# A ring of 17 weight tiles in order of use, 30 experts written out, and a last expert with its own slots and sums in PSUM

**Trace summary.** The page is one execution under the profiler, slowest core; times in us unless marked ns, Lnnn a source line. Parts: engine busy times, 40 slices in busy tenths (PEclk is TensorE's granted clock), DMA queues, the critical chain, the costliest instruction groups (busy, mean ns, idle before and its releaser), DMA issues.

```text
span 1256.2 us, 15025 instructions
## 1 busy us (share of the span) xinstructions
PE 1167.1 (93%) x5436; PEld 528.8 (42%) x5436; DVE 413.4 (33%) x689; ACT 223.8 (18%) x336; POOL 8.7 (1%) x17
## 2 busy tenths in 40 slices
PE   6999999999999999999999999999999999999997
PEld 4887777876333333333333333333333333323232
DVE  5664556764323222222222222222222222222222
ACT  3444546442010000010000001100000000000001
POOL 0100000000000000000000000000000000000000
PEclk9999999999999999999999999999999999999999
DMA  8553444589699999999999999999999999999996
GB/s 303 190 192 134 149 156 134 188 326 417 282 401 417 418 417 417 417 417 417 418 418 418 418 418 418 418 417 418 418 418 418 418 418 418 417 418 418 417 418 254
DMA packets 95412, 452.35 MB, mean 360 GB/s; under 512 B 7296, under 2 KB 7328, under 8 KB 62560
## 3 DMA queue, kind: packets, MB, share of 16 engines
q1 hardware_dynamic: 93936, 447.77, 88.5%
q0 software_dynamic: 784, 2.38, 0.6%
q10 hardware_dynamic: 672, 1.92, 0.5%
HBM read 450.99 MB, written 1.05 MB: 360 GB/s over the span
## 4 chain that ended last, share of the span: by engine, by line
PE 34%; SPq 33%; DMA 25%; issue 4%; DVE 2%; ACT 2%; DVEq 0%; ACTq 0%
DMA raw<-in_w_mlp 23%; SPq L459 16%; SPq L468 15%; PE PS L1307 9%; PE PS L1132 5%; PE PS L1133 5%; PE PS L1134 5%; PE PS L1316 3%; DMA hi_raw<-in_w_mlp 2%; PE PS L1149 1%; PE PS L1128 1%; PE PS L1285 1%; SPq L482 1%; ACT mix_hi L558 1%; PE PS L1333 1%
## 5 line engine op out<-in xcount | busy, mean ns | idle before, releaser
L1307 PE MATMUL PS<-merge_raw,XG 128*64 128x512 f32 x1240 | 273.1, 595 | 0.0
L1307 PE MATMUL PS<-raw,XG 128*64 128x512 f32 x768 | 182.5, 602 | 31.3 <-DMA raw<-in_w_mlp 28.2
L1316 PE MATMUL PS<-hi_raw,AT 128*64 128x512 f32 x768 | 181.7, 599 | 30.9 <-DMA hi_raw<-in_w_mlp 30.8
L1307 PEld LDWEIGHTS PS<-merge_raw,XG 128*64 128x64 f32 x1240 | 86.0, 137 | 182.0 <-issue 174.8
L1050 DVE TENSOR_SCALAR hT<-PS 128x512 f32<-128x512 f32 x32 | 22.1, 692 | 386.1 <-PE PS L1307 386.1
L697 ACT ACTIVATE hT<-hT 128x512 f32<-128x512 f32 x32 | 20.2, 630 | 590.3 <-DVE hT L1050 590.3
L1307 PEld LDWEIGHTS PS<-raw,XG 128*64 128x64 f32 x768 | 48.4, 136 | 164.3 <-DMA raw<-in_w_mlp 97.7
L1316 PEld LDWEIGHTS PS<-hi_raw,AT 128*64 128x64 f32 x768 | 49.1, 136 | 158.0 <-DMA hi_raw<-in_w_mlp 92.6
L743 DVE TENSOR_TENSOR rest<-raw,mix_hi 128x2048 fp32r<-128x2048 f32 x38 | 86.9, 2291 | 57.8 <-ACT mix_hi L558 57.6
L983 DVE COPY XG<-PS 128x512 f32<-128x512 f32 x33 | 22.8, 691 | 249.8 <-PE PS L1292 249.8
L990 DVE TENSOR_TENSOR X<-X,PS 128x512 f32<-128x512 f32 x128 | 79.4, 682 | 62.5 <-PE PS L1333 62.5
(11 more groups left out here) (241 smaller groups left out, 869.6 us busy)
## 6 DMA issues: line engine op xcount, KB each, us to landing
merge_raw<-in_w_mlp SPq DMA_DIRECT2D x155, 1024.0 KB, 19.3
raw<-in_w_mlp SPq DMA_DIRECT2D x128, 1024.0 KB, 23.9
hi_raw<-in_w_mlp SPq DMA_DIRECT2D x96, 1024.0 KB, 24.8
raw<-in_w_in SPq DMA_DIRECT2D x26, 1024.0 KB, 4.9
raw<-in_w_mem_kv SPq DMA_DIRECT2D x4, 1024.0 KB, 4.9
raw<-in_w_out SPq DMA_DIRECT2D x4, 1024.0 KB, 4.9
raw<-in_w_br_moba SPq DMA_DIRECT2D x2, 1024.0 KB, 5.0
raw<-in_w_br_ret SPq DMA_DIRECT2D x2, 1024.0 KB, 5.0
```

What stands on the lines that cost most here:

```text
L1307: mm = pe.matmul(PS[h * SL:(h + 1) * SL, n * 512:(n + 1) * 512], XG[:, u, :], tile[:, h * D + n * 512:h * D + (n + 1) * 512], start=False, ...
L1316: mm = pe.matmul(banks[2][n * SL:(n + 1) * SL, :], AT[:, 2 * v + c, :], tile[:, c * D + n * 512:c * D + (n + 1) * 512], start=(v == 0 and ...
```

**Old kernel.**

| | before |
|---|---|
| time, median of 3 runs | 1260.94 us (1258.55 to 1261.08) |
| the profiled execution: time | 1257.99 us |
| its span | 1256.2 us |
| TensorE (PE) busy | 1167.1 us (93%) |
| VectorE (DVE) busy | 413.4 us (33%) |
| ScalarE (ACT) busy | 223.8 us (18%) |
| data moved | 452.35 MB, mean 360 GB/s |
| rate of the queues, 420 to 1200 us | 417 to 418 GB/s |
| first loads of expert weights issued | 261.83 us |
| first up product | 302.55 us |

**Computes.**

```python
def moe_ffn(x, g_ffn, w_router, b_router, w_mlp1, b_mlp1, w_mlp2, b_mlp2):
    xt = rms_norm(x, g_ffn).reshape(N, D)
    logits = (xt @ w_router + b_router).astype(jnp.float32)
    top_v, top_e = lax.top_k(logits, TOP_K)                   # 4 of 32
    wts = jax.nn.softmax(top_v, axis=-1).astype(x.dtype)
    ...                                                       # tokens grouped by expert
    def expert_block(args):
        xblk, e = args
        hdn = xblk @ w_mlp1[e] + b_mlp1[e]                    # 1024 -> 2048
        x_glu = jnp.minimum(hdn[:, ::2], SWIGLU_LIMIT)
        x_lin = jnp.clip(hdn[:, 1::2], -SWIGLU_LIMIT, SWIGLU_LIMIT)
        act = x_glu * jax.nn.sigmoid(SWIGLU_ALPHA * x_glu) * (x_lin + 1.0)
        return act @ w_mlp2[e] + b_mlp2[e]                    # 1024 -> 1024
    ...                                                       # weighted sum per token, added to x
```

**Change tried.** The 17 slots become one ring, filled in the order in which TensorE uses the tiles: load n goes into slot n modulo 17 and waits for the use of load n-17. As 17 and 12 don't divide each other, the slot of a tile differs from item to item, so 30 items are written out in the programs of TensorE and of the sync engine; only items beyond 30 and before the last run in a loop. ScalarE and VectorE keep their loops, up to the last item. The last item is taken out of the loop: its down tiles have slots of their own in the ring, the last in two halves with a semaphore each; its scatter matrix, activations and rows have tiles of their own. The residual X is put into PSUM by a product with the identity, the rows of the last two items are summed onto it there, and ScalarE and VectorE copy the sums out and store them from two queues. The order of the first 17 slots is that of before. The diff, cut:

```diff
+LOOPED = NE - 2
+LOADS = [("up", 0, u) for u in range(W1U)]
+for _j in range(1, LOOPED + 1):
+    LOADS += [("up", _j, u) for u in range(W1U)] + [("down", _j - 1, v) for v in range(W2U)]
+SLOTS_N = 17
+LAST_BANK = {(0, 0): 4, (0, 1): 3, (1, 0): 7, (1, 1): 5}
+SLOT = {load: n % SLOTS_N for n, load in enumerate(LOADS)}
+USE = {load: n // SLOTS_N for n, load in enumerate(LOADS)}
+LAST_DOWN = [(len(LOADS) + v) % SLOTS_N for v in range(W2U)]
+assert not set(LAST_DOWN) & {SLOT[load] for load in LOADS[-IU:]}
...
-        ring = [merge_raw[3]] + merge_raw[0:3] + [merge_raw[4]] + raw + hi_raw
...
-        sb("b2_and_alibi", [P, 2048 + 1536 - 128 - 3 * 256])
+        ends = sb("b2_and_alibi", [P, 2048 + 1536 - 128 - 3 * 256])
+        SS2 = ends[:, 0:256].rearrange("p (t s) -> p t s", t=TT)
+        STL = ends[:, 256:768]
+        AT2 = ends[:, 768:1280].rearrange("p (k s) -> p k s", s=SL)
+        Y2 = ends[:, 1280:1792]
         low_raw = sb("low_raw", [P, 2048])
-        early = gate_raw + [prob_raw, low_raw, mT[:, :, :].rearrange("p k s -> p (k s)")]
+        ring = [merge_raw[3]] + merge_raw[0:3] + [merge_raw[4]] + gate_raw + [prob_raw] + raw + hi_raw
+        ring += [low_raw, mT[:, :, :].rearrange("p k s -> p (k s)")]
...
-        def weight_tile(j, u):
-
-            if isinstance(j, int) and j == 1 and u < len(early):
-                return early[u], early_in[u], 16
-            return ring[u], ring_in[u], 16 * (j + 1 if isinstance(j, int) and j < 2 or u >= len(early) else j)
+        def weight_tile(kind, j, u):
+
+            if isinstance(j, int):
+                load = (kind, j, u)
+                return ring[SLOT[load]], ring_in[SLOT[load]], 16 * (USE[load] + 1)
+            load = (kind, LOOPED if kind == "up" else LOOPED - 1, u)
+            return ring[SLOT[load]], ring_in[SLOT[load]], 16 * j + 16 * (USE[load] + 1 - load[1])
+
+        def last_down_tile(v):
+            n = len(LOADS) + v
+            return ring[LAST_DOWN[v]], ring_in[LAST_DOWN[v]], 16 * (n // SLOTS_N + 1)
...
+            def mixer_left(slot):
+
+                if slot == 0:
                     sp.wait_ge(silu_done, 2)
-                elif u <= 3:
+                elif slot <= 3:
                     sp.wait_ge(unit_used, UNITS_DONE[GI["out0"] - 1])
-                elif u == 4:
+                elif slot <= 6:
                     sp.wait_ge(y_done, 4)
-                elif u <= 8:
-                    sp.wait_ge(unit_used, N_MIX - MIX_RING + (u - 5) + 1)
-                else:
-                    sp.wait_ge(unit_used, max(m for m in SPLIT_UNITS if HI_SLOT[SPLIT_UNITS.index(m)] == u - 9) + 1)
-
-            def early_left(u):
-
-                if u <= 1:
-                    sp.wait_ge(y_done, 4)
-                elif u == 2:
+                elif slot == 7:
                     sp.wait_ge(b1l, 1)
-                elif u == 3:
+                elif slot <= 11:
+                    sp.wait_ge(unit_used, N_MIX - MIX_RING + (slot - 8) + 1)
+                elif slot <= 14:
+                    sp.wait_ge(unit_used, max(m for m in SPLIT_UNITS if HI_SLOT[SPLIT_UNITS.index(m)] == slot - 12) + 1)
+                elif slot == 15:
                     sp.wait_ge(unit_used, N_MIX)
                 else:
                     sp.wait_ge(logits_done, TT)
 
-            w1, w2 = a["w_mlp1"][0], a["w_mlp2"][0]
-
-            def load_w1(j, e, units=range(W1U)):
-                for u in units:
-                    if isinstance(j, int) and j == 0:
-                        mixer_left(u)
-                    elif isinstance(j, int) and j == 1 and u < len(early):
-                        early_left(u)
-                    elif isinstance(j, int) and j == 2 and u < len(early):
-                        sp.wait_ge(up_used, u + 1)
+            def slot_free(n):
+
+                if n < SLOTS_N:
+                    mixer_left(n)
+                else:
+                    kind, j, u = LOADS[n - SLOTS_N]
+                    if kind == "up":
+                        sp.wait_ge(up_used, W1U * j + u + 1)
                     else:
-                        sp.wait_ge(up_used, W1U * (j - 1) + u + 1)
-                    tile, landed, _ = weight_tile(j, u)
-                    sp.dma_start(tile[:, :], w1[e, u * P:(u + 1) * P, :].rearrange("e p n -> p (e n)")).then_inc(landed, 16)
-
-            def load_w2(j, e):
-                for v in range(W2U):
-                    if isinstance(j, int) and j == 0:
-                        mixer_left(W1U + v)
-                    else:
-                        sp.wait_ge(down_used, W2U * (j - 1) + v + 1)
-                    tile, landed, _ = weight_tile(j, W1U + v)
-                    sp.dma_start(tile[:, :].rearrange("p (k n) -> p k n", k=2),
-                                 w2[e, 2 * v * P:(2 * v + 2) * P, :].rearrange("e (k p) n -> p (e k) n", p=P)).then_inc(landed, 16)
-
-            first, second, third = slice(0, 1), slice(1, 2), slice(2, 3)
-            load_w1(0, first, range(5))
-            load_w1(1, second, range(3))
-            load_w1(0, first, range(5, W1U))
-            load_w2(0, first)
-            load_w1(1, second, range(3, len(early)))
-            load_w1(2, third, range(len(early)))
-            load_w1(1, second, range(len(early), W1U))
-            load_w1(2, third, range(len(early), W1U))
-            load_w2(1, second)
+                        sp.wait_ge(down_used, W2U * j + u + 1)
+
+            def load_w1(e, u, tile, landed):
+                sp.dma_start(tile[:, :], w1[e, u * P:(u + 1) * P, :].rearrange("e p n -> p (e n)")).then_inc(landed, 16)
+
+            def load_w2(e, v, tile, landed):
+                sp.dma_start(tile[:, :].rearrange("p (k n) -> p k n", k=2),
+                             w2[e, 2 * v * P:(2 * v + 2) * P, :].rearrange("e (k p) n -> p (e k) n", p=P)).then_inc(landed, 16)
+
+            for n, (kind, j, u) in enumerate(LOADS[:-IU]):
+                slot_free(n)
+                tile, landed, _ = weight_tile(kind, j, u)
+                if kind == "up":
+                    load_w1(slice(j, j + 1), u, tile, landed)
+                else:
+                    load_w2(slice(j, j + 1), u, tile, landed)
+
             def expert(j):
                 return bass.ds(sp.value_load(items[0:1, bass.ds(j, 1)], min_val=0, max_val=NE - 1), 1)
 
+            def load_item(j):
+                e = expert(j)
+                for u in range(W1U):
+                    sp.wait_ge(up_used, W1U * (j - 1) + u + 1)
+                    tile, landed, _ = weight_tile("up", j, u)
+                    load_w1(e, u, tile, landed)
+                e = expert(j - 1)
+                for v in range(W2U):
+                    sp.wait_ge(down_used, W2U * (j - 2) + v + 1)
+                    tile, landed, _ = weight_tile("down", j - 1, v)
+                    load_w2(e, v, tile, landed)
+
             late_in_sbuf(sp, ("tab",))
             n_items = number_of_items(sp)
-            with sp.Fori(3, n_items) as j:
-                load_w1(j, expert(j))
-                load_w2(j - 1, expert(j - 1))
-            load_w2(n_items - 1, expert(n_items - 1))
-            for i, (n, t) in enumerate([(n, t) for t in range(TT) for n in range(2)]):
-                sp.wait_ge(sc_add, 4 * (n_items - 1) + (i + 1))
-                sp.dma_start(out[0, t * P:(t + 1) * P, 512 * n:512 * n + 512], X[:, t, 512 * n:512 * n + 512]).then_inc(out_dma, 16)
+            with sp.Fori(LOOPED, n_items) as j:
+                load_item(j)
+            e = expert(n_items - 1)
+            for v in range(W2U):
+                kind, j, u = LOADS[len(LOADS) + v - SLOTS_N]
+                sp.wait_ge(*((up_used, W1U * j + u + 1) if kind == "up" else (down_used, W2U * j + u + 1)))
+                tile, landed, _ = last_down_tile(v)
+                if v < W2U - 1:
+                    load_w2(e, v, tile, landed)
+                else:
+                    for c, half_in in enumerate((landed, last_half)):
+                        rows = (2 * v + c) * P
+                        sp.dma_start(tile[:, c * D:(c + 1) * D], w2[e, rows:rows + P, :].rearrange("e p n -> p (e n)")).then_inc(half_in, 16)
+            for t in range(TT):
+                sp.wait_ge(end_dve, t + 1)
+                sp.dma_start(out[0, t * P:(t + 1) * P, 512:D], X[:, t, 512:D]).then_inc(out_dma, 16)
             sp.wait_ge(out_dma, 16 * 4)
...
-            with act.Fori(2, n_items) as j:
+            with act.Fori(2, n_items - 1) as j:
                 body(j)
-            scatter_matrix(n_items - 1)
-            output_rows(n_items - 1)
+            j = n_items - 1
+            act.wait_ge(swi, 4 * j + 1)
+            act.activation(sig, glu, ACT.Sigmoid, scale=ALPHA).then_inc(sgm, 1)
+            act.wait_ge(st_pe, j)
+            act.activation(STL, banks[6], ACT.Copy).then_inc(st_act, 1)
+            act.wait_ge(tr_pe, j + 1)
+            act.activation(AT2.rearrange("p (h c) s -> p h c s", h=2),
```

(136 more changed lines are left out.)

**Estimate beforehand.** The prediction took weight loads to bound the kernel from the first expert on: 1261 - 8 (idle queue) - 6 (tail) + 2 (longer code), about 1249 us, range 1244 to 1266, with chances 0.60 faster, 0.14 within 0.2%, 0.26 slower.

**Effect.** Change in run time: -0.74%.

| | before | after |
|---|---|---|
| time, median | 1261.01 us (1258.55 to 1261.36, 4 runs) | 1251.01 us (1250.09 to 1252.45, 4 runs) |
| ratio of the times, 95% interval | | 0.9926 [0.9909, 0.9943] |
| the profiled execution: time, span | 1257.99, 1256.2 us | 1252.45, 1250.6 us |
| TensorE busy | 1167.1 us | 1167.3 us |
| instruction packets (q8) | 14, 0.23 MB | 43, 0.70 MB |

The change is faster by 10.0 us, between 7.2 and 11.5 us by the interval. The two profiled executions differ by only 5.6 us: the one of before was faster than all four runs of its kernel in the table, the one of after was the slowest of its own, and its mixer, which the change doesn't touch, was 2 us later at the first load.

The account below looks back on a forecast made before the run.

Parts of the forecast that it names:

- the loads bound the kernel: From the first expert on, weight loads bound: an expert's twelve tiles cost 30.1 us, TensorE needs 26.6 us.
- writing the experts out gains nothing by itself: Experts' code: writing it out gives nothing by itself; only idle time of the queue and the tail can be saved.
- the ring removes the idle time of the queue: Load queue during the second expert: rests about 10 us in the old slot order; order of use saves 8 us.
- The cost of the longer code: TensorE's code: 28 more bodies add about 0.47 MB of instruction packets; spread over 16 engines, 1 to 2 us.
- The strongest way to the other side: All instruction packets on one DMA engine, 18 us for 0.47 MB: time 1265 us; chance of slower overall 0.26.
- the end: After the last load: TensorE done 2.5 us behind instead of 7.2, copies and two store queues another 1: some 6 us.

**Why the forecast of 1249 us came out near 1251 us.**

The forecast was 1249 us; the change took the kernel from 1261.0 to 1251.0 us. The main cause of the gain is the ring: slots and loads in the order of use. In the old order the load queue stopped while the second expert's products ran, because one load waited 18.1 us for a tile that TensorE had yet to use; the ring of 17 lets it go on. One kernel had TensorE's experts written out and the old order of slots, another had the ring too (and with it the sync engine's loads written out), and both had the old end: they took 1265.2 and 1253.3 us, 11.9 us apart. The traces show 9 to 10 us of it as idle queue that is gone: measured by the bytes missing against 418 GB/s from 325 to 350 us, 11.2 us in the kernel before and 2.4 us in the full change, 12.4 and 2.4 us in the two kernels just named. From the first expert load to the last landing these two differ by 10.4 us (986.7 and 976.3 us); whether the rest of the 11.9 us is more than the scatter of the runs is not shown.

- That the loads bound the kernel, and that writing the experts out gains nothing by itself, was right. An expert costs TensorE 26.56 us, before and after, and its loads 30.1 us, and with TensorE's experts written out and nothing else changed the kernel took 4.4 us more.
- That the ring removes the idle time of the queue was right, and the 8 us forecast for it were low, by 1 to 2 us in the traces and by 4 us in the times: about 1 us was missed because the queue was not full in the 10 us behind the gap either (397 and 346 GB/s).
- The cost of the longer code failed in size. It was put at 1 to 2 us, with the 0.47 MB of added instruction packets spread over 16 DMA engines. The amount was right (0.23 to 0.70 MB), but with TensorE's experts written out alone it cost 4.4 us [3.3 to 6.2]. The packets hold up some engines more than others: the distance between the first and the last of a load's 16 signals stays near 3 us in the kernel before and grows to 6.8 us in the full change, and a tile is complete only with the last. With the experts written out alone, eight of the 16 signals of a late load came within 1.2 us and the other eight over 4 us after the first, so about half of the engines seem to carry all of the code. The strongest way to the other side, all packets on one engine at a cost of 18 us, didn't come about; the truth lay between.
- The term that failed most is the end, forecast as "TensorE to be done 2.5 us behind the last half tile instead of 7.2, and copies out of PSUM with stores on two queues to save another 1 us: some 6 us". With the new end alone the kernel gained 2.0 us [1.3 to 3.5]. The forecast took the last load of the kernel before to land near 1241.9 us, where the bytes of its queue fade; counted from TensorE's last wait it lands near 1243.9 us, and the records of landings say 1243.88 us, so the old distance was 5.2 us and not 7.2 us. The new one is 3.3 us and not 2.5 us, because the new end gives TensorE 3.6 us of identity products to do just there: in a kernel without them the last products end 1.6 us behind the last landing. The forecast had the last products run as the tiles land; in both of these kernels some 7 us of them stand in one piece behind TensorE's other work. And the copies from two engines, 0.7 us shorter than four additions, win nothing by the end of the span: 7.0 us after the products instead of 7.1 us.

So the forecast's terms of -8 us for the ring, -6 us for the end and +2 us for the code became about -12, -2 and +4 us by the medians: a sum of -10 us instead of -12 us. By the traces alone they are about -10, -2 and +5 us, -8 us in all, which lies within the interval too. That the time came near the forecast is in part luck: two terms were wrong by a factor of two or more, and the ring's larger gain made up for part of that.

The Trainium skill, "Runtime: NRT & Kernel Launch", section "Instruction fetch mechanics", says that instructions are refilled in blocks of 16 KiB and calls the cost of crossing into the next block "mostly hidden". The size agrees with this case (0.70 MB in 43 packets, 16.3 KB each). The cost does not agree in this case, where the data queue was full, and the measured 4.4 us decide.

Open: which of the 16 engines carried which packet is not in the trace, so the uneven share is inferred from the signals and from the durations of the packets. Sharing out the packets, or writing out fewer experts, wasn't tried.

**What to carry to other kernels.**

When loads bound a kernel and a ring of slots feeds them, fill it in the order of use, and look in the windows for a stretch where the queue's rate falls to zero while the consumer is busy: here its cause was the load at the head, and not the number of slots, which was 17 in both kernels at that point. Code written out wasn't free here, where the DMA engines were full (28 packets cost 4.4 us); price it by its instruction packets on the engine that gets most of them. Before overlapping an end with the last loads, add up the consumer's work from its last wait to its last product: if that is longer than the loads that remain, a new product there can lengthen the end, as the 3.6 us of identity products did in the traces here.

**What the runs showed of the hardware.**

From 380 us on, with the load queue full, an instruction packet of 16,384 bytes took 1.03 to 1.11 us in the records of the full change; a packet of 8,192 bytes of weights took 0.31 us. In the full change one came about every 30 us, and the distance between a load's first and last signal grew in steps of about 1 us, close to the time of one such packet. With TensorE's experts written out and nothing else changed, eight of a load's 16 signals fell behind the other eight, and the durations of the packets repeated with every eighth packet. That fits eight engines which take the packets in turn, fall behind by a packet's time with each, and don't catch up while all are busy; the engines themselves are not in the records.
